# An eight-core streaming encoder step: feed-forward output projections with both model halves in one step

**Profiler page.** One profiled execution on the slowest core, in us unless ns is written; L12 is line 12 of the kernel. 1 busy time (PEld: TensorE's weight loads), 2 busy tenths in 40 slices (PEclk: granted clock), 3 DMA queues, 4 the chain that ended last, 5 costly groups with the idle time before them and its releaser, 6 DMA issues.

```text
span 673.5 us, 9620 instructions; the slowest of 8 cores (668.3 to 673.5 us)
## 1 busy us (share of the span) xinstructions
PE 635.9 (94%) x2916; PEld 485.4 (72%) x2916; DVE 519.8 (77%) x473; ACT 473.3 (70%) x514; POOL 24.7 (4%) x39
## 2 busy tenths in 40 slices
PE   0899999989999999999999899999999999999994
PEld 0667777767777876777777677777777787677763
DVE  1688788868888378968788887887888738888884
ACT  3497677668777369767777977777877727877663
POOL 2200000010100010000000000000010000000000
PEclk9899999989999999999999999999999999999998
DMA  8979999999999669999999999999998966999970
GB/s 218 336 241 329 345 334 341 341 320 325 342 301 335 235 209 310 328 339 343 339 341 312 316 331 337 343 342 343 315 346 265 343 231 221 328 336 343 343 270 27
DMA packets 29856, 206.16 MB, mean 306 GB/s; under 512 B 3722, under 2 KB 3850, under 8 KB 5488
## 3 DMA queue, kind: packets, MB, share of 16 engines
q1 hardware_dynamic: 28032, 199.23, 88.3%
q0 software_dynamic: 1776, 6.31, 2.9%
HBM read 204.41 MB, written 1.12 MB: 305 GB/s over the span
## 4 chain that ended last, share of the span: by engine, by line
PE 75%; DMA 9%; ACT 7%; issue 5%; DVE 3%; ACTq 0%; SPq 0%; DVEq 0%
PE psum L761 22%; PE psum L765 22%; PE psum L762 22%; DMA raw<-in_weights 9%; PE psum L773 3%; ACT w_hi L454 2%; PE psum L931 2%; PE psum L918 2%; ACT w_hi L457 1%; DVE w_lo L614 1%; DVE w_lo L619 1%; PE psum L891 1%; ACT L513 1%; ACT gate L513 1%; DVE hidden L666 1%
## 5 line engine op out<-in xcount | busy, mean ns | idle before, releaser
L614 DVE TENSOR_TENSOR w_lo<-raw,w_hi 128x2048 fp32r<-128x2048 f32 x172 | 389.1, 2283 | 10.1 <-ACT w_hi L457 9.9
L457 ACT ACTIVATE w_hi<-raw 128x2048 fp32r<-128x2048 f32 x172 | 328.1, 1916 | 61.6 <-DMA raw<-in_weights 37.6
L761 PE MATMUL psum<-w_hi,x_hi 128*112 128x512 f32 x448 | 181.6, 405 | 1.1 <-ACT gate L543 1.0
L762 PE MATMUL psum<-w_hi,x_lo 128*112 128x512 f32 x448 | 175.9, 393 | 0.0
L765 PE MATMUL psum<-w_lo,x_hi 128*112 128x512 f32 x448 | 121.7, 393 | 0.3 <-DVE w_lo L614 0.3
L761 PEld LDWEIGHTS psum<-w_hi,x_hi 128*112 128x112 f32 x448 | 78.1, 174 | 28.2 <-issue 5.3
L761 PE MATMUL psum<-w_hi,y_hi 128*112 128x512 f32 x240 | 96.1, 400 | 0.6 <-DVE y_lo L619 0.6
L765 PEld LDWEIGHTS psum<-w_lo,x_hi 128*112 128x112 f32 x448 | 78.0, 174 | 25.4 <-issue 0.7
L762 PE MATMUL psum<-w_hi,y_lo 128*112 128x512 f32 x240 | 95.4, 398 | 0.0
L762 PEld LDWEIGHTS psum<-w_hi,x_lo 128*112 128x112 f32 x448 | 78.4, 175 | 22.4
L765 PE MATMUL psum<-w_lo,y_hi 128*112 128x512 f32 x240 | 75.6, 396 | 0.0
(11 more groups left out here) (98 smaller groups left out, 396.6 us busy)
## 6 DMA issues: line engine op xcount, KB each, us to landing
raw<-in_weights SPq DMA_DIRECT2D x188, 1024.0 KB, 11.5
cache_t<-in_cache_k_t POOLq DMA_DIRECT2D x2, 1024.0 KB, 12.1
rows_in<-in_cache_v POOLq DMA_DIRECT2D x2, 1024.0 KB, 14.3
rows_in<-in_mem_t SPq DMA_DIRECT2D x2, 512.0 KB, 9.8
pool_w<-in_pool_w POOLq DMA_DIRECT2D x2, 256.0 KB, 8.8
x<-in_x SPq DMA_DIRECT2D x1, 448.0 KB, 13.9
cache_t<-in_final_norm POOLq DMA_DIRECT2D x1, 448.0 KB, 5.0
out_y<-qp SPq DMA_DIRECT2D x2, 224.0 KB, 2.6
```

Source lines behind the costliest of these rows:

```text
L457: last = act.activation(w_hi[:, i % N_SPLIT, :], raw[:, i % N_RAW, :], ACT.Copy)
L614: last = dve.tensor_tensor(w_lo[:, i % N_SPLIT, :], raw[:, i % N_RAW, :], w_hi[:, i % N_SPLIT, :].bitcast(f32), ALU.subtract)
L761: pe.matmul(out, a_hi, hi[:, cols], start=first, stop=False)
L762: pe.matmul(out, a_lo, hi[:, cols], start=False, stop=False)
```

**Old kernel.**

| | before |
|---|---|
| time, median of 3 | 673.43 us |
| profiled execution, span of the slowest core | 673.5 us (cores: 668.3 to 673.5) |
| PE matmul busy | 635.9 us, 94%, 2916 instructions |
| DVE busy | 519.8 us, 77% |
| ACT busy | 473.3 us, 70% |
| weight queue, share of 16 DMA engines | 88.3% |
| granted clock, cores | 0.991 to 0.998 |

**Reference program.**

```python
def swiglu_ffn(h, w_in, w_out):
    g, u = jnp.split(h @ w_in, 2, axis=-1)
    return (jax.nn.silu(g) * u) @ w_out          # w_in 1024 x 5632, w_out 2816 x 1024

def layer(x, l, ...):                            # two layers, all float32
    x = x + 0.5 * swiglu_ffn(rms_norm(x, ffn_norm[l, 0]), ffn_w_in[l, 0], ffn_w_out[l, 0])
    mix, ... = token_mix(rms_norm(x, mix_norm[l]), ...)
    x = x + mix
    x = x + cross_attend(rms_norm(x, xattn_norm[l]), mk, mv, xattn_wq[l], xattn_wo[l])
    x = x + 0.5 * swiglu_ffn(rms_norm(x, ffn_norm[l, 1]), ffn_w_in[l, 1], ffn_w_out[l, 1])
    return x, ...
```

**Change tried.** For `j` from 0 to 9 the step of half 0 is skipped by PE, and the step of half 1 does both halves: the first two passes over chunk 0 into bank 0, chunk 0 into bank 1, chunk 1 into bank 0, chunk 1 into bank 1, and then the third pass in the same order. The last chunk, `j` = 10, keeps its two steps. The wait on `x` at `j` = 0 is for both halves. The plan and the programs of the other engines are the same.

```diff
                     f, j, half = step[1:]
                     i = UNIT_OF["out", f, j, 0]
                     b = 4 * (f // 2) + 3 * (f % 2)
+                    both = j < NJ - 1
+                    if both and half == 0:
+                        continue
+                    halves = range(2) if both else (half,)
                     if j == 0 and b:
-                        pe.wait_ge(x_done, 2 * (b - 1) + half + 1)
+                        pe.wait_ge(x_done, 2 * b)
                     wait_turn(pe, "turn_h", f, j)
-                    last = three_passes(i, [(acc(half)[0:R, :], h_hi[:, j % 2, c * R:(c + 1) * R], h_lo[:, j % 2, c * R:(c + 1) * R],
-                                             quarter(2 * half + c), j + c == 0, j == NJ - 1 and c == 1) for c in range(2)])
+                    last = three_passes(i, [(acc(n)[0:R, :], h_hi[:, j % 2, c * R:(c + 1) * R], h_lo[:, j % 2, c * R:(c + 1) * R],
+                                             quarter(2 * n + c), j + c == 0, j == NJ - 1 and c == 1)
+                                            for c in range(2) for n in halves])
                     if j == NJ - 1:
                         last.then_inc(acc_done, 1)
                     elif half:
```

**Estimate beforehand.** PE was taken to bound the kernel where the change acts. Four block ends losing 1.39 us each gave 5.6 us, less 0.6 us given back: 5.0 us slower, so 678.4 us, range 675.2 to 680.6 us.

**Outcome.** Slower: a run takes 0.82% more time than it did.

| | before | after |
|---|---|---|
| time, median of 4 runs each | 673.24 us (672.65 to 674.76) | 678.75 us (677.84 to 679.80) |
| ratio to before | | 1.0082, 95% interval 1.0068 to 1.0095 |
| profiled execution, slowest core | 673.5 us | 678.3 us |
| profiled execution, mean of the 8 cores | 671.3 us | 675.9 us |
| PE waiting for the hidden chunk, mean of the 8 cores | 6.9 us | 11.7 us |

The change costs 5.5 us. Some executions, whatever the kernel, show a lower granted clock on one die or both and take longer; the times and ratios of this document leave them out. The work of the engines is what it was: these are lines of the page of the kernel after (busy us, share of the span, instructions; the weight queue with packets, MB, share of 16 DMA engines).

A forecast was written before the change was run, and what follows sets the result against it.

The forecast's parts named there:

- the sum: Ends of the four feed-forward blocks: 4 x 1.39 = 5.6 us lost, less 0.6 us, leaving 5.0 us.
- Each stall grows by the whole 1.39 us: End of each of four blocks: without six filler matmuls, PE idles 1.39 us longer before the last transposition, 5.6 us together.
- The filler does not earn this back behind the transposition.: Last block's end: split ready 0.44 us before the second half ended, so that wait was already covered and nothing is regained.
- Alternating the banks should bring nothing.: Joined steps: a matmul to the other bank begins as soon after its forerunner as one that stays; no gain.
- 0.6 us given back: Later norms or splits behind weights that arrive and are split during the longer stalls: 0.6 us off the loss.
- The weight supply is close behind PE: Rival: weight queue 88% busy, later bubbles shrink by catching up, loss only 0.5 us, 673.9 us; no separate chance given.

**Why the prediction came out, and where it was incomplete.**

The prediction was 678.4 us and the measurement 678.75 us. The main cause was named rightly. That the number came so close is in part luck: the sum had no term for the clock, it counted the longer waits 0.7 us too high, and in the executions that were profiled about 1.8 us went the other way for reasons that are largely open.

The main cause of the slowdown: joining the two halves moved half 0 of chunk 9, six matmuls or 1.39 us, from ahead of the last hidden chunk's transposition to behind it, at the end of each of the four feed-forward blocks. Ahead of it they had covered the time in which ACT and DVE make the chunk. The idle time of PE at these places rose from 2.16 to 7.03 us a core. This is shown: with chunk 9 left as it was and all other chunks joined, the kernel took 0.9988 of the time before (interval 0.9967 to 1.0009); with only that half moved and no banks alternated it took 1.0113 (1.0073 to 1.0153); with chunk 9 alone joined, 1.0138 (1.0112 to 1.0164).

Point by point:

- "Each stall grows by the whole 1.39 us", 5.6 us in four blocks. It was 4.87 us. Three of the blocks grew by 1.24 to 1.47 us, the first by only 0.72 us. There the wait already varied from 0 to 2.35 us between cores before the change, depending on how late a weight rounding of 2.56 us on ACT ran in front of the gate (the first step of ACT and DVE in making the chunk): it began at 135.45 us on a core without a wait, and at 137.79 us, after waiting for its weights, on one with a wait of 2.29 us. Why the wait grew less in this block was not tested.
- "The filler does not earn this back behind the transposition." Right: behind the transposition PE next needs the last chunk split into its high and low parts. At the end of the second block on core 0 these were ready at 350.30 us, and PE had matmuls of chunk 9 until about 352.0 us.
- "Alternating the banks should bring nothing." Nearly: from the first matmul of a chunk to the first one behind it the joined step took 2.788 us and the two steps 2.794 us, in the mean of some 320 chunks each at the full clock. By this 40 steps would give about 0.3 us. The kernel with 36 joined steps and the old block ends was not measurably faster.
- The sum had no term for the clock. This is the step that failed: it counted a wait of PE at the length of the wait. Behind the longer idle time the granted clock was at half (0.50, the 1.2 GHz level) for 3.41 us, in which matmuls began 0.43 us apart instead of 0.23; that costs about 1.6 us on a core. There were 14 such stretches on 8 cores after the change and 5 before, so 9 / 8 x 1.6 = 1.8 us a core as an estimate. Six of the nine, or 1.2 us a core, followed waits that the change had lengthened, at the end of the last block: from the last transposition to the beginning of the last matmul the six cores took 7.14 to 7.23 us, and the two cores without such a stretch 5.60 and 5.63 us. The other three stood at the first hidden chunk of the third block, where PE's wait was 2.08 us before and 1.99 us after. With the old block ends and all other chunks joined, on another chip, six of 8 cores had one there, so these three can't be put down to the change. When six matmuls without use filled the idle time, the kernel took 1.0051 of the time before (1.0034 to 1.0067) and the changed kernel on the same chip 1.0093 (1.0058 to 1.0127). Each of the four times of the changed kernel was longer than each of the nine of the filled one. In their profiles the stretches fell from 22 to 7, and those at block ends from 15 to 2.
- "0.6 us given back" because weights arrive and are split during the longer stall. By the items above the mean core should be 4.9 + 1.8 - 0.3 = 6.4 us later, and it was 4.6 us later. Of the missing 1.8 us, 0.9 us lie in the first block between its first and its last hidden chunk, which took 92.66 us before and 91.74 us after. No wait had been lengthened up to there, so this part is no give-back. The other 0.9 us may be one, or a difference between executions; no run tells.
- "The weight supply is close behind PE", by which later waits would shrink until only 0.5 us were lost. This did not come: 5.5 us were lost, and PE's idle time of all kinds, between its first and its last matmul, rose from 12.8 to 16.8 us a core.

On the clock, the Trainium skill says in "TensorE: Matmul & The Clock Gate", section "What's actually happening", that the gate grants TensorE either full or half of its pulses according to how busy it has been. This case's traces agree: the granted clock was 1.00 or 0.50, and at the block ends the half came during or behind idle times of PE, the shortest 1.75 us and the longest 5.0 us.

The remedy follows from the same runs: joining the halves did no measurable harm anywhere but at chunk 9 (0.9988 with the others joined), where the plan uses one half as filler ahead of the transposition.

**What to carry to other kernels.**

Before merging two steps, look at what the order of work places between them: here four of forty merges took the cover from a latency of 1.59 us and cost the whole 0.8%, and the other thirty-six cost nothing that could be measured. Work moved from ahead of one wait to ahead of the next fills nothing if the next was already covered, as it was here. And where TensorE is the busy engine, count a new idle time at more than its length, as its clock may be at half for some microseconds afterwards; look at the granted clock in the stretch behind each long wait.

**What the hardware showed beyond what was expected.**

- Matmuls whose result nobody reads made the kernel faster. Six of them in each of four idle times of PE lowered the ratio from 1.0093 to 1.0051 on one chip, and gave 1.0050 on another. In the profiled executions of the first pair the half-clock stretches went from 22 to 7, and those at block ends from 15 to 2.
- A half-clock stretch followed an idle time on some cores and not on others in the same execution. At the end of the last block of the changed kernel, idle times of 1.85 to 3.04 us were followed by one on 6 cores, and those of 1.67 and 1.75 us on the other two were not. Length alone does not decide: in the same kernel on the last chip a core had an idle time of 3.31 us at the end of the first block without one, and another had one behind 1.75 us.
- The same idle place differed by chip: the wait at the end of the first block was 1.4 to 2.8 us with the changed kernel on the first chip, and 1.4 to 4.2 us on the last one.
